# Decoder trunk step: first cache gather and encoder weights in two halves, other transfers and blocks moved, position bias as four column tiles

### What does this kernel compute?

```python
def _compress(kv, w1, pe, w2):
    ...
    ch = kv.reshape(B, n_str, CMP_STRIDE, 2, KV_HEADS, HEAD_DIM)
    pre = 0.0
    for m in range(span):
        sl = slice(m * CMP_STRIDE, (m + 1) * CMP_STRIDE)
        a = jnp.einsum('bnjkgd,jkdh->bnkgh', ch, w1[sl]) + jnp.einsum('jkd,jkdh->kh', pe[sl], w1[sl])[:, None, :]
        pre = pre + a[:, m:m + n_cmp]
    comp = jnp.einsum('bnkgh,khd->bnkgd', jax.nn.gelu(pre), w2)
```

### What was edited?

`w1` is fetched in 16 transfers of 128 KB, counted on two semaphores: those of steps 0 to 3 and those of steps 4 to 7. The first gather becomes two, of 8 row positions each, with indices of their own; the steps from the fifth on wait for the second. The prompt and sample rows are now issued behind the first two conditioning blocks' weights. All six conditioning blocks stand between steps of sequences 1 and 2, `turn_ada` in sequence 3, the norm of the rows in sequence 2 and their scaling after the gather of sequence 4. The position bias is summed with stationary tiles that are 32 columns wide, in four column tiles of the array, and the four partial sums are added by a multiplication with `sel_ada`.

```diff
@@ -85,6 +85,7 @@
     PPS = page // ST
 
     cmp_rows = cache_cmp_kv.rearrange("l n (s j) k g d -> (l n s) (j k g d)", j=ST)
+    half_rows = cache_cmp_kv.rearrange("l n (s j) k g d -> (l n s) (j k g d)", j=ST // 2)
     slc_rows = cache_slc_kv.rearrange("l n (s j) k g d -> (l n s) (j k g d)", j=4)
 
     with ExitStack() as ctx:
@@ -187,7 +188,8 @@
         ramp_i = at("ramp_i", [P, PW // P, HIST + 1], R_HT + 16384, I32)
         x_rows = at("x_rows", [P, NT + 1, D], R_Z)
         x_sq = at("x_sq", [P, D], R_HT + 11264)
-        pe_rows_sum = at("pe_rows_sum", [2, 2 * HID], R_KV + 4608)
+        pe_rows_sum = at("pe_rows_sum", [P, 2 * HID], R_KV + 4608)
+        pe_wide = at("pe_wide", [P, 2 * JP, SLOT], R_HT + 11264)
         wcols = [at(f"wcols{u}", [P, KC, 512], R_W + u * KC * 512 * 4) for u in range(2)]
         z_gate = at("z_gate", [P, NT + 1, D], R_Z)
         kv = at("kv", [P, NT + 1, 2 * KV + 3 * H], R_KV)
@@ -342,8 +344,8 @@
 
         assert ST == 16 and WJ == 4
         EXPS = 7
-        ADA_AT = {JP + 5: 2, JP + 6: 3, JP + 7: 4, 2 * JP: 5}
-        ADA_TURN = 2 * JP + 2
+        ADA_AT = {JP + 2: 0, JP + 3: 1, JP + 7: 2, 2 * JP: 3, 2 * JP + 5: 4, 2 * JP + 6: 5}
+        ADA_TURN = 3 * JP
         NZ = len(Z_BLOCKS) * (NT + 1)
         Z_LEAD = 2
         z_solid, z_split = [], []
@@ -379,7 +381,8 @@
         ident_made = sem("ident_made")
         page_in = sem("page_in")
         vec_in = sem("vec_in")
-        phi_in = sem("phi_in")
+        phi_in = [sem(f"phi_in{u}") for u in range(2)]
+        half_in = sem("half_in")
         dve_own = sem("dve_own")
         act_own = sem("act_own")
         silu_c = sem("silu_c")
@@ -546,8 +549,16 @@
             select(ident[:], ident[:], [[-1, P]], 0, 1, ALU.not_equal, 1.0)
             pool.drain().then_inc(ident_made, 1)
             pool.wait_ge(strides_made, 1)
-            gather_cache(0)
+            halves = quad_i[:, 0, 0:2]
+            for half in range(2):
+                own_step.done(pool.tensor_scalar(halves[:, half:half + 1], stride_f[:, 0:1], 2.0, float(half), ALU.mult, ALU.add))
+            for half in range(2):
+                pool.indirect_dma_start(
+                    out=caches[0][:, half * ST // 2:(half + 1) * ST // 2].rearrange("p j c -> p (j c)"), out_offset=None,
+                    in_=half_rows, in_offset=bass.IndirectOffsetOnAxis(ap=halves[:, half:half + 1], axis=0),
+                ).then_inc((cache_in[0], half_in)[half], 16)
             pool.wait_ge(cache_in[0], 16)
+            pool.wait_ge(half_in, 16)
             gather_cache(1)
 
             select(sel_prompt[:], sel_prompt[:], [[0, P]], 0, 1, ALU.not_equal, 1.0)
@@ -576,7 +587,7 @@
             for b in range(2, DB):
                 pool.wait_ge(pairs_turned[1], (b - 1) * JP)
                 gather_cache(b)
-                if b == 3:
+                if b == 4:
                     pool.wait_ge(rstd_made, 1)
                     for t in range(NT + 1):
                         rows = P if t < NT else NS
@@ -677,9 +688,12 @@
             sp.dma_start(page_i[:, 0:DB], page_table.rearrange("b i -> i b"), allow_slow_non_contiguous=True).then_inc(page_in, 16)
 
             w1_rows = phi_w1.rearrange("l (c j) k d h -> j k d (l c) h", j=2)
-            for j in range(2):
-                for k in range(2):
-                    sp.dma_start(w1[j * d:(j + 1) * d, :, k, :], w1_rows[j, k]).then_inc(phi_in, 16)
+            for part in range(2):
+                for m in range(2):
+                    some = slice(m * JP + part * JP // 2, m * JP + (part + 1) * JP // 2)
+                    for j in range(2):
+                        for k in range(2):
+                            sp.dma_start(w1[j * d:(j + 1) * d, some, k, :], w1_rows[j, k][:, some]).then_inc(phi_in[part], 16)
             vec_load(w2[:], phi_w2.rearrange("l k h d -> h (l k) d"))
             vec_load(c_rows[0:1, :], c_prompt)
             vec_load(c_rows[1:NB, :], c_sample)
@@ -690,8 +704,6 @@
             pe_rows = phi_pe.rearrange("l (c j) k d -> k (l c) j d", j=2)
             for k in range(2):
                 vec_load(vec[r + k * 2 * JP:r + (k + 1) * 2 * JP, :].rearrange("c (j d) -> c j d", j=2), pe_rows[k])
-            sp.dma_start(x_rows[:, 0:NT, :], x_prompt[0].rearrange("(t p) c -> p t c", p=P)).then_inc(x_in, 16)
-            sp.dma_start(x_rows[0:NS, NT, :], x_sample.rearrange("b t c -> (b t) c")).then_inc(x_in, 16)
             sp.wait_ge(ident_made, 1)
             for n in range(len(POOL_WINDOWS)):
                 a, b = n % 2 * d, n // 2
@@ -709,6 +721,9 @@
                 c0, width = (n * 512, 512) if n < n_ada else IN_BLOCKS[n - n_ada]
                 src = (w_ada if n < n_ada else w_in)[0, :, c0:c0 + width]
                 sp.dma_start(wcols[n % 2][:, :, 0:width], src.rearrange("(c p) n -> p c n", p=P)).then_inc(wcols_in[n % 2], 16)
+                if n == 1:
+                    sp.dma_start(x_rows[:, 0:NT, :], x_prompt[0].rearrange("(t p) c -> p t c", p=P)).then_inc(x_in, 16)
+                    sp.dma_start(x_rows[0:NS, NT, :], x_sample.rearrange("b t c -> (b t) c")).then_inc(x_in, 16)
                 if n - n_ada == 2:
 
                     sp.wait_ge(job_out[1], by[first_job[1] - 1][1])
@@ -817,26 +832,26 @@
                 last.then_inc(turned_small, 1)
 
                 pe.wait_ge(vec_made, 1)
-                pe0 = 5 * KC
                 for c in range(2 * JP):
-                    last = pe.matmul(ps[0:2, 3, 0:2 * HID], vec_t[:, pe0 + c:pe0 + 2 * JP + c + 1:2 * JP],
-                                     w1[:, c].rearrange("p k h -> p (k h)"), start=(c == 0), stop=(c == 2 * JP - 1))
+                    q = c % 4
+                    last = pe.matmul(ps[q * SLOT:(q + 1) * SLOT, 3, 0:2 * HID], pe_wide[:, c, :],
+                                     w1[:, c].rearrange("p k h -> p (k h)"), start=(c < 4), stop=(c >= 2 * JP - 4))
                 last.then_inc(pe_sum, 1)
 
             def turn_pe_bias():
 
                 pe.wait_ge(pe_rows_made, 1)
                 for k in range(2):
-                    last = pe.transpose(ps[:, 3, 2 * HID + 2 * k:2 * HID + 2 * k + 2], pe_rows_sum[:, k * HID:(k + 1) * HID],
-                                        ident[0:2, 0:2])
+                    last = pe.matmul(ps[:, 3, 2 * HID + 2 * k:2 * HID + 2 * k + 2], pe_rows_sum[:, k * HID:(k + 1) * HID],
+                                     sel_ada[:, 0:2], start=True, stop=True)
                 last.then_inc(pe_sum, 1)
 
             def ada_block(n):
 
                 pe.wait_ge(wcols_in[n % 2], 16 * (n // 2 + 1))
                 if n >= 2:
-                    pe.wait_ge(comp_k_out, 2)
-                    pe.wait_ge(comp_v_out, 2)
+                    pe.wait_ge(comp_k_out, 2 if n < 4 else 3)
+                    pe.wait_ge(comp_v_out, 2 if n < 4 else 3)
                     pe.wait_ge(ada_copied, n - 1)
                 for c in range(KC):
                     q = c % 4
@@ -847,6 +862,8 @@
             def turn_ada(part):
 
                 pe.wait_ge(ada_copied, n_ada)
+                pe.wait_ge(comp_k_out, 3)
+                pe.wait_ge(comp_v_out, 3)
                 for c in range(part * KC, (part + 1) * KC):
                     m = G * d + c * NB
                     last = pe.matmul(ps[:, 7, m:m + NB], ada_rows[:, c * P:(c + 1) * P], sel_ada[:], start=True, stop=True)
@@ -872,6 +889,8 @@
                 b, s = divmod(n, JP)
                 if s == 0:
                     pe.wait_ge(cache_in[b % 2], b // 2 * 16 + 16)
+                if n == JP // 2:
+                    pe.wait_ge(half_in, 16)
                 for j in range(2):
                     if 2 * n + j >= 3:
                         pe.wait_ge(pairs_out[1 - j], n + j + 1)
@@ -884,6 +903,7 @@
 
                 b, s = divmod(n, JP)
                 if b == 0:
+                    pe.wait_ge(phi_in[s // (JP // 2)], 16 * 8)
                     pe.wait_ge(w_both_made, s + 1)
                 for j in range(2):
                     pe.wait_ge(pairs_out[j], n + 3)
@@ -909,7 +929,6 @@
             n_ada = 3 * D // 512
             assert n_ada == 6
             pe.wait_ge(ident_made, 1)
-            pe.wait_ge(phi_in, 16 * 4)
             for n in range(JP):
                 turn_step(n)
                 if n:
@@ -926,8 +945,6 @@
             last.then_inc(turned_small, 1)
             turn_pe_bias()
             pe.wait_ge(cs_made, 1)
-            for n in range(2):
-                ada_block(n)
             pe.wait_ge(pe_bias_made, 1)
             pe.wait_ge(hist_out, 1)
             for n in range(JP, NSTEP):
@@ -1521,13 +1538,12 @@
                 copy_pairs(act, act.copy, 0, n)
                 silu_step(n)
             copy_sums(0)
-            for n in range(2):
-                copy_ada(n)
 
             act.wait_ge(sumsq_made, 1)
-            act.wait_ge(x_in, 32)
 
             def norm_step(s):
+                if s == 0:
+                    act.wait_ge(x_in, 32)
                 if s <= NT:
```

(16 more changed lines are left out.)

### What did one profiled run look like?

How to read it: one execution, slowest core, us unless ns; L and a number is a source line. 1 busy time by engine, 2 the same in 40 slices (tenths; PEclk the granted TensorE clock), 3 DMA queues, 4 the chain that set the end, 5 groups by cost and what they waited for, 6 DMA issues and landing times.

```text
span 804.5 us, 15333 instructions
## 1 busy us (share of the span) xinstructions
PE 735.1 (91%) x6221; PEld 534.0 (66%) x6221; DVE 417.6 (52%) x920; ACT 295.5 (37%) x794; POOL 110.5 (14%) x178
## 2 busy tenths in 40 slices
PE   0889999999998999999978899999999999998995
PEld 0857699999985778855545565666766677664441
DVE  0746568888873143203374576666444444443544
ACT  0327344444441011100155556563333333562411
POOL 2300160000000000000088202112112121000000
PEclk9999999999999999999999899999999999979998
DMA  9995934444000311220066710002176767332121
GB/s 247 335 347 213 403 139 157 157 158 157 1 1 1 97 40 53 79 86 1 1 219 284 293 58 1 2 1 93 56 239 230 243 219 248 130 137 64 53 88 44
DMA packets 37529, 108.09 MB, mean 134 GB/s; under 512 B 5715, under 2 KB 21122, under 8 KB 36307
## 3 DMA queue, kind: packets, MB, share of 16 engines
q1 hardware_dynamic: 31699, 56.77, 21.2%
q0 software_dynamic: 5760, 50.33, 16.8%
HBM read 101.80 MB, written 11.55 MB: 141 GB/s over the span
## 4 chain that ended last, share of the span: by engine, by line
PE 77%; DMA 5%; DVE 5%; POOL 4%; SPq 3%; ACT 3%; issue 2%; POOLq 0%; ACTq 0%; DVEq 0%
PE ps L902 13%; PE ps L1086 8%; PE ps L1084 8%; PE ps L1400 7%; PE ps L1230 6%; DMA wcols<-in_w_ada 5%; PE ps L879 5%; PE ps L1161 3%; PE ps L1311 3%; PE ps L1112 3%; PE ps L1136 2%; PE ps L1295 2%; PE ps L1243 2%; SPq L675 2%; PE ps L1256 2%
## 5 line engine op out<-in xcount | busy, mean ns | idle before, releaser
L902 PE MATMUL ps<-xd,w 128*128 128x192 f32 (+1 forms) x512 | 93.0, 325 | 0.0
L902 PEld LDWEIGHTS ps<-xd,w 128*128 128x128 f32 x512 | 84.8, 190 | 0.0
L879 PE MATMUL ps<-ident,cache 128*128 128x128 f32 x384 | 54.3, 279 | 20.0 <-DMA w<-in_phi_w 19.1
L1086 PE MATMUL ps<-wcols,hT 128*128 128x384 f32 (+1 forms) x192 | 66.8, 507 | 3.0 <-issue 3.0
L1230 PE MATMUL ps<-zw,hT 128*128 128x256 f32 x256 | 65.2, 396 | 3.1 <-ACT z_gate L1640 2.2
L1084 PE MATMUL ps<-hT,wcols 128*128 128x288 f32 x256 | 64.7, 410 | 0.0
L879 PEld LDWEIGHTS ps<-ident,cache 128*128 128x128 f32 x384 | 46.2, 145 | 25.8 <-issue 23.3
L1415 ACT COPY xt<-ps 64x384 f32<-64x384 f32 x64 | 30.2, 471 | 85.2 <-PE ps L879 84.9
L1950 DVE TENSOR_REDUCE peak<-ps 128x2 f32<-128x1024 f32 (+3 forms) x48 | 39.5, 823 | 36.5 <-PE ps L1115 36.5
L1603 ACT ACTIVATE probs<-ps,peak 128x512 f32<-128x512 f32 (+3 forms) x96 | 49.9, 526 | 19.6 <-DVE peak L1950 19.2
L1086 PEld LDWEIGHTS ps<-wcols,hT 128*128 128x128 f32 x192 | 36.8, 194 | 30.3 <-issue 15.1
(11 more groups left out here) (332 smaller groups left out, 1183.9 us busy)
## 6 DMA issues: line engine op xcount, KB each, us to landing
wcols<-in_w_ada SPq DMA_DIRECT2D x6, 2048.0 KB, 10.5
win_rows<-in_state_win_kv SPq DMA_DIRECT2D x8, 768.0 KB
out<-in_state_win_kv SPq DMA_DIRECT2D x1, 6048.0 KB
zw<-in_w_in SPq DMA_DIRECT2D x4, 1024.0 KB, 6.6
wcols<-in_w_in SPq DMA_DIRECT2D x2, 1536.0 KB, 12.4
w_o<-in_w_out SPq DMA_DIRECT2D x1, 3072.0 KB, 11.3
w<-in_phi_w SPq DMA_DIRECT2D x4, 512.0 KB, 8.7
x_rows<-in_x_prompt SPq DMA_DIRECT2D x1, 2048.0 KB, 16.5
```

The lines of the kernel that those rows point to most:

```text
L879: last = pe.transpose(ps[:, (2 * n + j) % 3, c * P:(c + 1) * P], caches[b % 2][:, 2 * s + j, c * P:(c + 1) * P], ident[:])
L902: last = pe.matmul(out, w[:, k, :], x[:, k * G:(k + 1) * G, 0:width], start=(s == 0 and k == 0), stop=(s == JP - 1), skip_group_check=True)
L1086: last = pe.matmul(ps[:, job_bank[j], 0:width], hT[:, c, t * P:(t + 1) * P], w[:, c, col:col + width], **flags)
```

### How fast was the old version?

| what | before |
|---|---|
| median of 3 runs | 807.26 us (805.85 to 807.83) |
| profiled execution, its own time | 806.2 us |
| its span | 804.5 us |
| busy share PE, DVE, ACT, POOL | 91%, 52%, 37%, 14% |
| mean granted TensorE clock | 0.98 |
| chain that ended last: PE, DMA | 77%, 5% |

### Did it help?

Faster: a run takes 1.2% less time than it did.

| what | before | after |
|---|---|---|
| median | 807.55 us (4 runs, 805.85 to 808.63) | 798.17 us (4 runs, 790.39 to 801.04) |
| ratio after / before | | 0.9884, 95% interval 0.9851 to 0.9918 |
| profiled execution: own time, span | 806.2, 804.5 us | 795.62, 793.9 us |
| TensorE starts on the first sequence | 23.39 us | 13.96 us |
| second sequence begins | 61.20 us | 47.30 us |

The change is faster by 1.2%, 9.4 us by the medians. The profiled executions differ by 10.6 us: the cache stage ends 11.1 us earlier, and the unchanged part behind it takes half a microsecond more. The four runs of the kernel after lie 10.7 us apart, those before 2.8 us.

The account below looks back on a forecast made before the run. TensorE was taken to bound the cache stage. Gains of 7.5 + 4.8 + 2.8 = 15.1 us, less 3.8 us for returning blocks, plus 1.6 us of vanished waits, gave 12.9 us net: 794.4 us, range 790.5 to 800.5 us.

Parts of the forecast that it names:

- The start: Start of the cache stage: TensorE would begin at 15.9 us instead of 23.39 us, 7.5 us earlier.
- the fifth step did not wait for the second halves: First sequence: second halves would land near 23 us, before the fifth step near 27 us, so nothing is given back.
- The position bias: Between the first two sequences: 2.0 us instead of 7.07 us, less 0.25 us for an extra copy: 4.8 us won.
- VectorE's small work: Between the first two sequences: blocks and wait, 4.8 us, leave; TensorE then waits 2.0 us for this work; 2.8 us won.
- The second sequence: Its start, at 61.20 us before, would come 7.5 + 4.8 + 2.8 = 15.1 us earlier, near 46 us.
- The blocks' return between the steps: Two conditioning blocks return between steps, costing 3.8 us; later w_ada waits of 0.65 and 0.93 us vanish, winning 1.6 us.
- What follows the cache stage only moves forward: The code behind the cache stage would start earlier, with no gain or loss of its own in the sum.
- the strongest way to the other side: Granted clock three hundredths lower in the 560 us behind the cache stage: about 811 us; slower overall given chance 0.03.

### Why the prediction came out as it did

The main cause of the 9.4 us is that TensorE starts on the first sequence 9.4 us earlier (13.96 us against 23.39 us) while what would have stopped it in the next 40 us was moved out of its way. That the two figures are equal is chance. Stretch by stretch, the profiled executions give: 9.4 us won at the start, 1.0 us lost in the first sequence, 5.4 us won from there to the second sequence (the position bias, and the two conditioning blocks that left), 2.8 us given back up to the input projection. That is 11.1 us in the stage, which takes in the start and the eight sequences. The unchanged part behind it took 0.5 us more.

Neither half does it alone. With only the halved gather and weights, the kernel took 811.19 us, 0.7% more than before: TensorE ran into waits of 5.82 and 1.64 us for w_ada, and the second sequence began at 61.84 us instead of 61.20 us. With everything but the halved start it took 806.78 us, no different from before (ratio 1.0004, 0.9973 to 1.0034), and its projection began only 2.1 us earlier than before. The full change was then taken back one piece at a time. The input projection starts at 235.3 us in the change, 244.3 us with the start undone, 242.0 us with the prompt rows ahead of w_ada again, 241.2 us with the two conditioning blocks back between the sequences. Those three losses, 9.0, 6.7 and 5.9 us, add up to far more than the 11.1 us that the stage won, so they are not shares of it. Each stands on one profiled execution, and in such executions TensorE's start varied by up to 1.7 us with nothing changed ahead of it. With the prompt rows ahead, TensorE stood 5.99 us for a small load that took 22.0 us to land; in the kernel before, with the rows ahead too, it took 14.8 us. By the whole time, the start and the order of the loads are clearly needed (ratios to before of 1.0004, 0.9973 to 1.0034, and 0.9976, 0.9954 to 0.9998, against 0.9884 for the change), but the place of the two blocks is not told apart from noise (0.9922, 0.9876 to 0.9969, against 0.9851 to 0.9918). Moving the norm of the rows and the turn of the conditioning vector was not tried alone.

Point by point:

- **The start** was put at 15.9 us, 7.5 us earlier; it came at 13.96 us, 9.4 us earlier. The half gather landed 8.1 us after its issue, as assumed, and the issue came at 5.83 us, half a microsecond later than the 5.33 us of the kernel before, as assumed too. These two terms add up to 13.9 us, so the other 2 us of the forecast had no term behind them. As forecast, the fifth step did not wait for the second halves. But 1.0 us went back at once, which the forecast put at nothing: the first sequence took 24.3 us from its first transpose to its last product, against 23.3 us before. Eight products of its first step took 2.36 us against 1.50 us, and 1.45 us later on. The record gives a clock of 1.00 there, but the first twelve transposes took 2.8 us in both kernels, as long as later at a granted 0.50, so by the durations TensorE began at the lower clock in both and left it later in the change.
- **The position bias** was put at 2.0 us against 7.07 us. This is the first step that failed, by its cost: it took 3.61 us in the profiled execution. The estimate itself was sound at the full clock: with the two blocks put back, the same 32 matmuls ran at a granted clock of 1.00 and took 1.93 us. What was missed is that TensorE would be granted 1.2 GHz there. Even so the tiles pay: with the bias summed as before, the stretch from the turn of the small vectors to the second sequence took 11.93 us instead of 9.05 us. The whole time, 801.14 us, does not tell that kernel from the change (ratio 0.9900 to 0.9955, against 0.9851 to 0.9918).
- **VectorE's small work**, hidden before behind the conditioning blocks, was forecast to make TensorE wait 2.0 us, and it waited 2.13 us. What it did to the clock was not forecast: the first steps of the second sequence ran at a granted clock of 0.50. With that work moved ahead, the idle was 0.30 us, the clock stayed at 1.00, and the projection began 2.6 us earlier still, of which 1.0 us behind the start of the second sequence. The whole time showed no gain from it (ratio 0.9889, against 0.9884).
- **The second sequence** was put near 46 us and began at 47.30 us: 1.9 us more won at the start, less 1.0 us of the first sequence, 1.6 us of the bias, and 0.6 us in the small matmuls and copies between.
- **The blocks' return between the steps**, 3.8 us less 1.6 us of waits that vanish, was forecast as 2.2 us net; it was 2.8 us (188.0 us from the second sequence to the projection, against 185.2 us), and no block waited for its weights. The fall of the clock at its start accounts for this: it was worth 1.0 us, as said above. The stage won 11.1 us of the 12.9 us forecast.
- **"What follows the cache stage only moves forward"** is the step that failed most by its mechanism. The forecast named the granted clock as the strongest way to the other side, but its sum had nothing for it. In eight profiled kernels with the same code there, that part took between 557.1 and 563.9 us. It went roughly with the granted clock: 557.1 to 561.5 us in five kernels with a mean of 0.97 there, 561.5 to 563.9 us in three with 0.95 or 0.96. With the halved gather and weights alone the clock stood near 0.5 from 710 to about 737 us, where the kernel before had 0.80 to 1.00, and the part took 5.8 us longer. In the profiled execution of the change it cost 0.5 us; its four runs lie between 790.39 us (mean clock 0.975) and 801.04 us (0.960). The mean clock does not tell the whole of it, since the profiled run of 795.62 us also had 0.975.

So the direction and most of the size were right, and part of that is luck. The sum had the start too small, and put the slow clock and the small losses around it at nothing; these errors partly cancelled: 12.9 us were forecast, 11.1 us won in the stage, 10.6 us in the profiled execution, 9.4 us by the medians. The forecast also added its terms as if each stood by itself. That did no harm because it judged the full change; for the start alone, its term of 7.5 us would have stood for a kernel that lost 5.5 us.

What stays open: why the clock falls behind one wait of a given length and not behind another of the same length, what shifts the stretches of the unchanged part to the lower clock, and what held one 120 KB load for 22.0 us. No run here held the rest fixed and moved only that.

### What carries over to other kernels?

Before an early start is priced, walk on from the new start to each wait that follows and ask when its data lands: the transfers keep their old order and bytes, and the first one that was just in time before is the new wall. Small loads that the engine needs soon belong ahead of large ones that it needs late: here 120 KB landed 14.3 to 22.0 us after their issue with 2.3 MB of rows ahead of them, and 8.4 to 9.8 us without. When work is moved out from between two stages, look for what it had been hiding on other engines, and move that work too.

### What did the runs show of the hardware?

- A granted clock of one half after short waits. Five kernels with the tiled bias had 1.35 or 1.36 us of idle time ahead of it. In two the clock was low from its start (3.61 and 3.62 us for the bias), in two it fell on the way (2.58 and 2.73 us), in one not at all (1.93 us). Three kernels with the bias in one group had 1.12 or 1.13 us there, and in none did it fall during the bias. So the length of the wait does not settle it, and these kernels cannot part the wait from the tiles. The clock was also low behind, or fell within, waits of 2.13, 2.19 and 5.82 us. The two levels are 1.2 and 2.4 GHz, as the Trainium skill has them (TensorE: Matmul & The Clock Gate, section "What's actually happening"); the 0.57 of a 4 us stretch is a mean of the two.
- Column tiles at the full clock: 32 matmuls of 256 columns took 7.07 us in one group and 1.93 us in four column tiles, 3.7 times less. The Trainium skill (TensorEngine Tiling (Array Packing), section "Theoretical Speedup") gives up to 4 times for a small dimension of at most 32, and the trace agrees.
- A small load waits for what is ahead of it in its queue: behind the rows 120 KB landed 14.8, 14.3 and 22.0 us after their issue in three kernels, without them 8.4 to 9.8 us in five. The Trainium skill (DMA: Bandwidth & Descriptors, section "Two DMAs through the same engine are not ordered") says that within one queue of one DMA engine the descriptors start in order, and this agrees, but for the 22.0 us: a load of 128 KB issued just ahead of that one took 13.5 us.
- The same 560 us of code took up to 6.8 us more or less with the granted clock, which is more than most of the terms of this change. A change of under 1% is better judged in the stage where it acts, by a landmark such as the first matmul of the next stage, than by the whole time alone, and in more than one profiled execution, as the landmark has its own spread: TensorE's start lay between 13.96 and 15.66 us in six kernels with the same code ahead of it.
